# mLSTM denominators summed in blocks on VectorE, and products taken ahead of a weight split

## The chip, the cores and the metric

The kernel runs on one core of one Trainium2 chip. The metric is the device time of one execution in microseconds; lower is better. The time of the kernel before is the median of three runs. The profile is of one further execution, taken by the hardware profiler.

## What is computed

Two transformer blocks over 512 tokens of width 1024, in fp32 (the first block has 16 more tokens in front). The change touches one part of the first block's token mixer, an mLSTM with 4 heads of 128. Cut to what matters, per head, with t the query's and s the key's position:

```python
proj = rmsnorm(x) @ w_in                  # u, q, k, v, o, gates, ga, gb
s    = (q @ k.T) * exp(log_d - m_t)       # causal: 0 for s > t
num  = s @ v                              # numerator
den  = sum(s, axis=-1)                    # denominator
h    = num / maximum(abs(den), exp(-m_t))
h    = h * rsqrt(mean(h * h) + eps) * g_head * sigmoid(o)
```

The kernel takes all 528 tokens as one causal chunk, which gives the same result as the chunks of the reference.

## The kernel before

Every large matrix product is a row of units. A unit is one 128 x 1024 tile of weights against 528 (or 516) token columns, and is computed with three products (high x high, high x low, low x high) so as to keep fp32's precision. For each unit SyncE loads `raw`, ScalarE copies its high half to `whi` (`split_hi`, L392), VectorE subtracts to get `wlo` (`split_lo`, L967), TensorE runs 8 blocks of 6 matmuls (L1939), and VectorE scales the result out of PSUM. There is a ring of 4 weight slots; both splits are made two units ahead (`LOOK = 2`).

The first block's input projection is units 0 to 36. Units 21 to 36 (`U_GA` on) are the 16 gate tiles, followed by two GLU units and eight merge units. Other work is placed by hand between units, by the unit's number n, in a separate program for each engine; semaphores tie them together, and each engine goes through its own list in order. The mLSTM of head h takes four units. With k = (n - 20) mod 4, at h = (n - 20) div 4:

- k = 0: TensorE broadcasts the decay rows to PSUM banks 4 to 7 (`mlstm_broadcast`, L2144). ScalarE copies and exponentiates them (`mlstm_weights`, L523; after the second operation it posts `bc_done`) and makes the decay weights `Wm` in five blocks of keys, with GpSimd adding the causal mask on the diagonal blocks; it then posts `w_ready`.
- k = 1: TensorE computes the scores into banks 4 to 7 once `bc_done` is posted (`mlstm_scores`, L2158). VectorE multiplies them with `Wm` in place (`mlstm_probs`, L1225) and posts `p_ready`.
- k = 2: TensorE multiplies `Wm` by the values into banks 4 and 5, then by a matrix of ones into banks 6 and 7, which gives the denominator in every partition (`mlstm_values`, L2169); it posts `nd_mm`. ScalarE waits for that and evacuates the denominator's square, the numerator and its square (`mlstm_num`, L546). VectorE takes the maximum (`mlstm_den`, L1235).
- k = 3: TensorE sums the numerator's squares over the partitions (`mlstm_norm`, L2182). VectorE and ScalarE normalise and split the output (`mlstm_out`, L1243 and L554).

`Wm` holds keys j*128 to j*128+127 in block j, and only the queries from j*128 on: 528, 400, 272, 144 and 16 columns, at the offsets `S_OFF`. ScalarE and GpSimd also make a convolution for the next head in the units listed in `CONV_AT`, which are k = 1 and k = 2 of heads 0 to 2: ScalarE four scaled copies (L512, L516), GpSimd three additions, ScalarE a sigmoid (L521), GpSimd a multiply. On ScalarE those copies come after the sigmoid of the gate tile and, for k = 2, after `mlstm_num`.

On VectorE the list for one n is: split the low half of unit n + 2; wait for unit n; evacuate it; then the mLSTM part for this k. The transposed values of the last quarter are also made on TensorE behind unit 23, in banks 6 and 7, after `densq_ready`.

Of the kernel before, what the change touches and what calls it, by code (L numbers as in the profile page):

```python
# [23 lines left out]
P = 128  # L24
# [3 lines left out]
T1 = SEQ + META  # L28
HALF = T1 // 2
# [9 lines left out]
HEADS1 = 4  # L39
# [8 lines left out]
LOOK = 2  # L48
# [107 lines left out]
def build(nc, w_units, x_t, cols_in, consts_in, sel_in, ssm_b_in, ssm_c_in, alibi_in, dil_in, out):  # L156
# [58 lines left out]
    Wm = at("w_mlstm", [1360], Zu)  # L215
# [70 lines left out]
    def sem(name):  # L286
        if name not in sems:
            sems[name] = nc.alloc_semaphore(name)
        return sems[name]
# [31 lines left out]
    def late(slot):  # L321
        return PS[:, 2 * slot:2 * slot + 2, :].rearrange("p a b -> p (a b)")[:, SEQ // 2:SEQ // 2 + TW]
# [17 lines left out]
    with block as block:  # L340
# [612 lines left out]
        def _(dve):  # L953
# [16 lines left out]
            def tt(o, a, b, op, s=None):  # L970
                Dv.do(v.tensor_tensor(o, a, b, op), s)  # L971
# [10 lines left out]
            def rstd(norm, n):  # L982

                shape = (lambda t: two(t[:, 0:n])) if n != SEQ else (lambda t: t[:, 0:SEQ])
                sums = PS[:, 4:6, 0:n // 2] if n != SEQ else PS[:, 4, :]
                u = {2: U_FFN}.get(norm)
                if norm < 5:
                    dve.wait_ge(sem("stat_part"), PRE.index(norm) + 1)
                    Dv.do(v.tensor_copy(shape(sq[1]), sums), sem("part_copied"))
                if u is not None:  # L990
                    split_lo(u + 3)
                if u is not None:
                    split_lo(u + 4)
                dve.wait_ge(sem("rsqrt_ready"), norm + 1)
                newton_sums(sums, sum_weight(norm), shape(acc), shape(sq[0]), shape(rs), sem("rs_ready"))
                Dv.fence()
# [228 lines left out]
            def mlstm_probs(h):  # L1225
# [4 lines left out]
                for j, (bank, c) in {1: (5, 0), 2: (4, 0), 3: (4, 272), 4: (4, 416)}.items():  # L1230
                    k = min(P, S_LEN[j])
                    w = Wm[0:k, S_OFF[j]:S_OFF[j] + S_LEN[j]]
                    stt(w, PS[0:k, bank, c:c + S_LEN[j]], sc, w, M, M, sem("p_ready") if j == 4 else None)

            def mlstm_den(h):  # L1235

                dve.wait_ge(sem("densq_ready"), h + 1)
                Dv.fence()
                tt(acc[:, :], acc[:, :], sq[1][:, :], ALU.max, sem("den_used"))
                Dv.fence()  # L1240
                ts(acc[:, :], acc[:, :], EPS, 1e-36, M, A_)
# [18 lines left out]
            for n in range(U_GLU):  # L1260
                turned = E_AFTER.index(n - 1) if n - 1 in E_AFTER else None
                if turned:
                    rotate(turned, 0, True)
                    rotate(turned, 1, False)
                if n - 2 not in E_AFTER and turned != 0:
                    split_lo(n + LOOK)
                if n == 0:
                    rstd(0, T1)
                dve.wait_ge(unit_done, n + 1)
                s = n % 2  # L1270
                if n < U_GATES:
                    if n >= 2:
                        dve.wait_ge(sem("u_turned"), n - 1)
                    tt(sq[n % 2][:, :].rearrange("p (s b c) -> p b c s", s=STEP, b=2),
                       pair(s).rearrange("p b (c s) -> p b c s", s=STEP),
                       two(rs[:, :]).rearrange("p b (c s) -> p b c s", s=STEP), M, evacuated)
                elif n == U_GATES:
                    dve.wait_ge(sem("u_turned"), CT)
                    tt(two(sq[0][0:4, :]), PS[0:4, 2 * s:2 * s + 2, 0:HALF], two(rs[0:4, :]), M)
                    tt(two(acc[0:4, :]), PS[32:36, 2 * s:2 * s + 2, 0:HALF], two(rs[32:36, :]), M, evacuated)  # L1280
                elif n < U_V:
                    if n == U_K:
                        dve.wait_ge(sem("c_ready"), STEP + 1)
                    tt(two(qk[:, n - U_Q, :]), pair(s), two(rs[:, :]), M, evacuated)
                elif n < U_O:
                    j = n - U_V
                    if j == 2:
                        Dv.fence()
                    if j == 3:
                        dve.wait_ge(sem("vt_mm"), 1)  # L1290
                    tt(two(vT[j][:, :]), pair(s), two(rs[:, :]), M, evacuated)
                elif n < U_GA:
                    tt(og[:, n - U_O, T0:T1], late(s), rs[:, T0:T1], M, evacuated)
                    if n == Y_AFTER[-1] + 1:
                        for j in range(CT):
                            dve.wait_ge(sem("ya_hi"), j + 1)
                            tt(yalo[:, j, :], ya[:, j, :], f32(yahi[:, j, :]), S_, sem("ya_lo"))
                else:
                    if n == U_GA + 11:
                        dve.wait_ge(sem("qk_ready"), 2 * HEADS1)  # L1300
                    tt(G[:, n - U_GA, T0:T1], late(s), rs[:, T0:T1], M, evacuated)
                if turned == 0:
                    split_lo(n + LOOK)
                    rotate(turned, 0, True)
                    rotate(turned, 1, False)
                if n - 2 in E_AFTER:
                    split_lo(n + LOOK)
                    rotate(E_AFTER.index(n - 2), 1, True)
                if n == 0:
                    step_sizes()  # L1310
                if n == 1:
                    discretise_1()
                    discretise_2()
                    discretise_3()
                    b_step(0)
                if n == 2:
                    b_step(1)
                if n == 3:
                    b_step(2)
                    b_step(3)  # L1320
                if n == U_GATES:
                    gate_inputs()
                if n == U_GATES + 1:
                    gate_rows()
                if n in E_AFTER:
                    rotate(E_AFTER.index(n), 0, False)
                if n >= U_GA - 1:
                    h, k = divmod(n - (U_GA - 1), 4)
                    if h < HEADS1:
                        (lambda h: None, mlstm_probs, mlstm_den, mlstm_out)[k](h)  # L1330


            for n in range(U_GLU, U_MERGE):
# [592 lines left out]
        def _(pe):  # L1926
# [87 lines left out]
            def halves(s, b0=None):  # L2014
                b = 2 * (s % 2) if b0 is None else b0
                return [(PS[:, b + h, 0:HALF], HALF * h, HALF) for h in range(2)]
# [151 lines left out]

            def mlstm_values(h):  # L2169
                pe.wait_ge(sem("p_ready"), h + 1)  # L2170
                for b, lhs in ((4, lambda j: vs[:, j, P * h:P * h + P]), (6, lambda j: ones)):
                    for k in range(2):
                        js = [j for j in range(5) if P * j < HALF * (k + 1)]
                        for j in js:
                            t0 = max(P * j, HALF * k)
                            n = HALF * (k + 1) - t0
                            o = S_OFF[j] + t0 - P * j
                            ins = mm(PS[:, b + k, t0 - HALF * k:HALF], lhs(j), Wm[:, o:o + n], start=(j == 0),
                                     stop=(j == js[-1]), skip_group_check=True)
                ins.then_inc(sem("nd_mm"), 1)  # L2180

            def mlstm_norm(h):  # L2182
                pe.wait_ge(sem("numsq_ready"), h + 1)
# [14 lines left out]
            for n in range(U_GLU):  # L2198
                if n == 0:
                    pe.wait_ge(sem("w0_lo"), 1)  # L2200
                    unit(n, 0, hhi, hlo, halves(n), sem("h1_lo"), after=first_after)
                    continue
                begin(n)
                if n == 1:
                    unit(n, 0, hhi, hlo, halves(n), after=lambda b: parts_sum(0, T1) if b == 0 else None)
                else:
                    unit(n, 0, hhi, hlo, halves(n) if n < U_O else late_halves(n))
                if 1 <= n <= CT:
                    turn_tokens(n - 1)
                if n in B_AFTER:  # L2210
                    b_transposes(B_AFTER.index(n))
                if n == GATE_AFTER:
                    gate_transposes()
                if n == K_AFTER:
                    ssm_kernel()
                if n in Y_AFTER:
                    ssm_out(Y_AFTER.index(n))
                if n in E_AFTER:
                    ssm_in(E_AFTER.index(n))
                if n in VT_AFTER:  # L2220
                    v_transposes(VT_AFTER.index(n))
                if n >= U_GA - 1:
                    h, k = divmod(n - (U_GA - 1), 4)
                    if h < HEADS1:
                        (mlstm_broadcast, mlstm_scores, mlstm_values, mlstm_norm)[k](h)
# [464 lines left out]
```

## Time and profile before

| | us |
|---|---|
| median of 3 runs | 1450.04 |
| lowest and highest | 1449.85 and 1450.05 |
| profiled execution | 1451.67 |
| span of its instructions | 1449.9 |
| TensorE matmuls busy | 1425.1 |
| TensorE weight loads busy | 1229.5 |
| VectorE busy | 844.1 |
| ScalarE busy | 606.9 |
| GpSimd busy | 305.1 |

Busy times are sums over the span, and TensorE's are modelled, since its matmuls are pipelined. The stage that the change touches lies between about 180 and 335 us of the span. All times "at" a point below are microseconds from the start of the span.

### The profile page before, as it was taken

To read this page: it belongs to the slowest core of one execution; us is meant where nothing else is said; L and a number is where in the kernel's file an instruction comes from. 1 tells how busy PE (TensorE), PEld (TensorE's weight loads), DVE (VectorE), ACT (ScalarE), POOL (GpSimd) and SP (SyncE) were. 2 spreads that over 40 slices of the span, in tenths; PEclk is the share of its full clock that TensorE was granted. 3 is DMA by queue.
4 is the path that set the end of the run, shared out by engine and by line. 5 is a ranking of instruction groups with operands and counts; after the bars stand their busy time and mean duration, and the time that the engine had idled before them with its cause. 6 is when DMAs were issued, how large, how long until landed. Compare 5 with 4: busy or idle time off the path is not lost.

```text
span 1449.9 us, 23195 instructions
## 1 busy us (share of the span) xinstructions
PE 1425.1 (98%) x9151; PEld 1229.5 (85%) x9151; DVE 844.1 (58%) x1267; ACT 606.9 (42%) x924; POOL 305.1 (21%) x287
## 2 busy tenths in 40 slices
PE   8999999999999999999999999999999999999999
PEld 7999999999998988998998777767678888888887
DVE  6888554457465543554355637898877534344355
ACT  6552577643343321222124445666645314233230
POOL 2660333300115621560364000002103000000000
PEclk9999999999999999999999999999999999999999
DMA  5212111223312322323233132101133323323321
GB/s 206 74 60 76 58 59 66 67 86 138 109 64 73 102 101 88 101 87 101 88 102 126 64 104 73 59 29 59 44 117 117 102 88 102 102 87 103 100 93 68
DMA packets 35846, 128.30 MB, mean 88 GB/s; under 512 B 4084, under 2 KB 4468, under 8 KB 35632
## 3 DMA queue, kind: packets, MB, share of 16 engines
q1 hardware_dynamic: 34608, 122.18, 25.5%
q10 hardware_dynamic: 864, 4.33, 0.8%
q8 instruction: 63, 1.03, 0.3%
q0 software_dynamic: 288, 0.57, 0.1%
q14 instruction: 23, 0.19, 0.0%
HBM read 124.92 MB, written 2.10 MB: 88 GB/s over the span
## 4 chain that ended last, share of the span: by engine, by line
PE 70%; DVE 11%; ACT 8%; POOL 7%; issue 2%; DMA 0%; ACTq 0%; DVEq 0%; SPq 0%; POOLq 0%
PE ps L1939 59%; PE ps L2345 3%; DVE w_lo L967 2%; POOL gate_conv L1757 2%; POOL conv_tmp L1860 2%; ACT w_hi L392 2%; DVE rot L971 2%; POOL phase_tmp L1757 1%; PE ps L2464 1%; PE ps L2441 1%; PE ps L2403 1%; ACT conv_tap L516 1%; DVE rot L1223 1%; POOL gate_conv L1857 1%; PE ps L2454 1%
## 5 line engine op out<-in xcount | busy, mean ns | idle before, releaser
L967 DVE TENSOR_TENSOR w_lo<-w_raw,w_hi 128x1024 fp32r<-128x1024 f32 (+2 forms) x225 | 294.1, 1309 | 168.1 <-ACT w_hi L392 167.1
L1939 PE MATMUL ps<-h_hi,w_hi 128*128 128x512 f32 (+3 forms) x1168 | 332.6, 334 | 5.1 <-DMA consts<-consts 2.2
L1939 PE MATMUL ps<-h_hi,w_lo 128*128 128x512 f32 (+3 forms) x1168 | 321.7, 325 | 0.0
L1939 PE MATMUL ps<-h_lo,w_hi 128*128 128x512 f32 (+3 forms) x1168 | 321.6, 324 | 0.0
L392 ACT ACTIVATE w_hi<-w_raw 128x1024 fp32r<-128x1024 f32 (+2 forms) x226 | 231.0, 1032 | 171.8 <-PE ps L1939 166.2
L1939 PEld LDWEIGHTS ps<-h_hi,w_hi 128*128 128x128 f32 x1168 | 196.8, 189 | 34.4 <-issue 11.7
L1939 PEld LDWEIGHTS ps<-h_lo,w_hi 128*128 128x128 f32 x1168 | 196.7, 189 | 19.7 <-issue 2.9
L1939 PEld LDWEIGHTS ps<-h_hi,w_lo 128*128 128x128 f32 x1168 | 196.4, 189 | 17.9
L1939 PE MATMUL ps<-f_hi,w_hi 128*128 128x256 f32 (+1 forms) x488 | 129.6, 319 | 0.0
L1939 PE MATMUL ps<-f_hi,w_lo 128*128 128x256 f32 (+1 forms) x488 | 129.6, 319 | 0.0
L1939 PE MATMUL ps<-f_lo,w_hi 128*128 128x256 f32 (+1 forms) x488 | 129.5, 319 | 0.0
L1939 PE MATMUL ps<-mlp_lo,w_hi 128*128 128x512 f32 (+1 forms) x264 | 101.1, 383 | 0.0
L1939 PE MATMUL ps<-mlp_hi,w_hi 128*128 128x512 f32 (+1 forms) x264 | 101.1, 383 | 0.0
L1939 PE MATMUL ps<-mlp_hi,w_lo 128*128 128x512 f32 (+1 forms) x264 | 101.1, 383 | 0.0
L1939 PEld LDWEIGHTS ps<-f_hi,w_hi 128*128 128x128 f32 x488 | 82.3, 188 | 7.9 <-DVE w_lo L967 0.4
L971 DVE TENSOR_TENSOR y_sum<-y_sum,ps 128x512 f32<-128x512 f32 (+2 forms) x40 | 27.0, 674 | 105.4 <-PE ps L1939 105.4
L1939 PEld LDWEIGHTS ps<-f_hi,w_lo 128*128 128x128 f32 x488 | 80.9, 188 | 6.7
L1939 PEld LDWEIGHTS ps<-f_lo,w_hi 128*128 128x128 f32 x488 | 80.9, 188 | 6.0
L1857 POOL TENSOR_SCALAR gate_conv<-gate_pad,cols 128x512 f32<-128x512 f32 x22 | 28.1, 1276 | 201.3 <-DVE gate_pad L971 201.3
L1939 PE MATMUL ps<-ffn_hi,w_hi 128*128 128x512 f32 (+1 forms) x170 | 65.6, 386 | 2.8 <-DVE ffn_lo L971 2.1
L1939 PE MATMUL ps<-ffn_lo,w_hi 128*128 128x512 f32 (+1 forms) x170 | 65.0, 382 | 0.0
L1939 PE MATMUL ps<-ffn_hi,w_lo 128*128 128x512 f32 (+1 forms) x170 | 64.9, 382 | 0.0
(381 smaller groups left out, 2235.6 us busy)
## 6 DMA issues: line engine op xcount, KB each, us to landing
w_raw<-w_units SPq DMA_DIRECT2D x227, 512.0 KB, 3.3
x<-x_t ACTq DMA_DIRECT2D x1, 2112.0 KB, 8.5
out<-out_tile SPq DMA_DIRECT2D x7, 256.0 KB, 2.0
x<-x_t ACTq DMA_DIRECT2D x3, 528.0 KB, 9.0
x<-x_t ACTq DMA_DIRECT2D x2, 264.0 KB, 4.5
consts<-consts SPq DMA_DIRECT2D x1, 320.0 KB, 6.7
b_step<-ssm_b SPq DMA_DIRECT2D x1, 256.0 KB, 10.3
c_step<-ssm_c SPq DMA_DIRECT2D x1, 256.0 KB, 11.0
```

The costliest lines, as they stand in the source:

```text
L392: A.do(dn.activation(whi[:, s % RING, 0:w], raw[:, s % RING, 0:w], ACT.Copy), hi_ready)
L516: A.do(dn.activation(tap[k % 3][:, 0:T1 - k], src[:, 0:T1 - k], ACT.Identity, scale=col("w_qk", 8 * (3 - k) + m)), sem("tap_ready"))
L967: Dv.do(v.tensor_tensor(wlo[:, s % RING, 0:w], raw[:, s % RING, 0:w], f32(whi[:, s % RING, 0:w]), ALU.subtract), lo_ready)
L971: Dv.do(v.tensor_tensor(o, a, b, op), s)
L1223: Dv.do(v.tensor_tensor_scan(w[:, g, :], decay, w[:, g, :], start, M, A_))
L1757: Po.do(g.tensor_tensor(o, a, b, op), s)
L1857: Po.do(g.tensor_scalar(dst[:, :], src[:, META:META + SEQ], w[0], w[3], M, A_))
L1860: Po.do(g.tensor_scalar(ctmp[:, :], src[:, META + k:META + k + SEQ], w[k], 0.0, M, A_))
L1939: ins = mm(o, wt[:, s % RING, w], xt[:, kx, c0:c0 + n], start=(b == 0 and a == 0), stop=(b == len(blocks) - 1 and a == 2))
L2345: ins = mm(PS[:, banks[t], :], xt[:, k, P * t:P * t + P], wt[:, s % RING, b * SEQ:b * SEQ + SEQ], start=(k == 0 and xt is h2hi and wt is w ...
L2403: mm(PS[:, qk_unit(i, w) % 2, :], blk64, sq[w][:, 0:SEQ], start=True, stop=True).then_inc(sem("qstat_mm"), 1)
L2441: ins = mm(PS[:, 2 + 3 * hh + bank, c:c + w], qa[i % 2][r, P * t:P * t + P], ka[i % 2][r, 0:w], start=False, stop=True, skip_group_check=T ...
```

## The change

In `mlstm_values` the product with ones is left out. VectorE adds blocks 1 to 4 of `Wm` for the same query into one tile (`mlstm_key_sums`, in `sq[0]`). TensorE's new `mlstm_key_sums` multiplies ones by the first 128 columns of block 0, waits for VectorE, and multiplies ones by the 400 remaining columns; it stands inside the next projection unit, behind its fourth block of eight, and posts `nd_mm`. On VectorE the sum tile holds block 0 plus the later blocks from column 128 on. For k = 1 the multiplication `mlstm_probs` now comes right behind the evacuation, ahead of the split of unit n + 2, and the block sums behind that split. `mlstm_den` moves from the end of k = 2 to k = 3, behind that unit's split and ahead of its evacuation. ScalarE's and GpSimd's programs are unchanged.

```diff
+            def mlstm_key_sums(h):
+                for j in range(1, 5):
+                    k, q = min(P, S_LEN[j]), slice(P * j, T1)
+                    Dv.fence()
+                    tt(sq[0][0:k, q], Wm[0:k, P:T1] if j == 1 else sq[0][0:k, q], Wm[0:k, S_OFF[j]:S_OFF[j] + S_LEN[j]], A_,
+                       sem("w_summed") if j == 4 else None)
...
-                if n - 2 not in E_AFTER and turned != 0:
+                h, k = divmod(n - (U_GA - 1), 4)
+                weighs = n >= U_GA - 1 and h < HEADS1 and k == 1
+                if n - 2 not in E_AFTER and turned != 0 and not weighs:
                     split_lo(n + LOOK)
                 if n == 0:
                     rstd(0, T1)
+                if n >= U_GA and h < HEADS1 and k == 3:
+                    mlstm_den(h)
                 dve.wait_ge(unit_done, n + 1)
...
+                if weighs:
+                    mlstm_probs(h)
+                    split_lo(n + LOOK)
+                    mlstm_key_sums(h)
...
-                        (lambda h: None, mlstm_probs, mlstm_den, mlstm_out)[k](h)
+                        (lambda h: None, lambda h: None, lambda h: None, mlstm_out)[k](h)
...
             def mlstm_values(h):
                 pe.wait_ge(sem("p_ready"), h + 1)
-                for b, lhs in ((4, lambda j: vs[:, j, P * h:P * h + P]), (6, lambda j: ones)):
-                    for k in range(2):
...
+                for k in range(2):
...
+                        mm(PS[:, 4 + k, t0 - HALF * k:HALF], vs[:, j, P * h:P * h + P], Wm[:, o:o + n], start=(j == 0),
+                           stop=(j == js[-1]), skip_group_check=True)
+
+            def mlstm_key_sums(h):
+                mm(PS[:, 6, 0:P], ones, Wm[:, 0:P], start=True, stop=True, skip_group_check=True)
+                pe.wait_ge(sem("w_summed"), h + 1)
+                mm(PS[:, 6, P:HALF], ones, sq[0][:, P:HALF], start=False, stop=True, skip_group_check=True)
+                mm(PS[:, 7, 0:HALF], ones, sq[0][:, HALF:T1], start=True, stop=True).then_inc(sem("nd_mm"), 1)
...
-                    unit(n, 0, hhi, hlo, halves(n) if n < U_O else late_halves(n))
+                    h, k = divmod(n - (U_GA - 1), 4)
+                    sums = (lambda b: mlstm_key_sums(h) if b == 3 else None) if n >= U_GA and h < HEADS1 and k == 3 else None
+                    unit(n, 0, hhi, hlo, halves(n) if n < U_O else late_halves(n), after=sums)
```

## Rows read from the trace of the kernel before

**Rows 1.** Page, part 1: busy us (share of the span) and instructions of each engine.

```profile
PE 1425.1 (98%) x9151; PEld 1229.5 (85%) x9151; DVE 844.1 (58%) x1267; ACT 606.9 (42%) x924; POOL 305.1 (21%) x287
```

**Rows 2.** Stretch table: length, busy PE, PEld, DVE, ACT, POOL, PE clock, DMA share, GB/s.

```profile
228.88:262.78 33.90, 33.30 (x249) 31.24 (x249) 16.49 (x22) 23.33 (x38) 13.22 (x13) 1.00 0.18 62
```

**Rows 3.** Chain that ended last, 234 to 262: start us, us, engine, tile and line.

```profile
239.69 1.52 DVE w_lo L967
...
241.21 0.62 DVE gates L971
...
252.17 0.62 ACT sq L529
...
260.31 0.70 DVE gates L971
```

**Rows 4.** Timeline, TensorE, heads 1 and 2: start us, us, instructions merged (xcount) [idle before].

```profile
228.88 2.88 PE L2178 MATMUL ps<-w_mlstm,v_tok 128*128 128x264 f32 x16
231.60 2.86 PE L2178 MATMUL ps<-w_mlstm,consts 128*128 128x264 f32 x16
234.30 0.48 PE L1939 MATMUL ps<-h_hi,w_hi 128*128 128x256 f32 x2
...
240.10 1.05 PE L2185 MATMUL ps<-sq,consts 128*128 128x264 f32 x4
240.79 0.59 PE L1939 MATMUL ps<-h_hi,w_hi 128*128 128x256 f32 x2
...
253.71 1.05 PE L2162 MATMUL ps<-qk 128*128 128x264 f32 x4
...
256.21 0.50 PE L1939 MATMUL ps<-h_hi,w_hi 128*128 128x256 f32 x2
...
262.78 2.88 PE L2178 MATMUL ps<-w_mlstm,v_tok 128*128 128x264 f32 x16 [0.60 <-DVE w_mlstm L980]
```

**Rows 5.** Timeline, ScalarE, VectorE and GpSimd, head 1, around the denominator's maximum.

```profile
234.54 0.59 ACT L550 ACTIVATE acc<-ps 128x528 f32<-128x528 f32 x1
234.71 1.34 POOL L1757 TENSOR_TENSOR qk<-conv,conv_tap 128x528 f32<-128x528 f32 x1 [0.91 <-ACT conv_tap L521]
235.16 1.45 DVE L971 TENSOR_TENSOR acc<-acc,sq 128x528 f32<-128x528 f32 x1 [1.73 <-ACT acc L550]
236.65 0.44 DVE L977 TENSOR_SCALAR acc<-acc 128x528 f32<-128x528 f32 x1
237.54 4.64 POOL L1757 TENSOR_TENSOR conv<-conv,conv_tap 128x527 f32<-128x527 f32 x3 [1.50 <-ACT conv_tap L516]
```

**Rows 6.** Timeline, TensorE, the value matmuls of head 0.

```profile
194.95 2.88 PE L2178 MATMUL ps<-w_mlstm,v_tok 128*128 128x264 f32 x16 [0.71 <-DVE w_mlstm L980]
```

**Rows 7.** Timeline, TensorE then VectorE, head 3 and the stages behind it.

```profile
296.67 2.88 PE L2178 MATMUL ps<-w_mlstm,v_tok 128*128 128x264 f32 x16 [0.59 <-DVE w_mlstm L980]
...
314.47 0.40 PE L1939 MATMUL ps<-ya_hi,w_hi 128*128 128x256 f32 x2
...
331.59 0.40 PE L1939 MATMUL ps<-ya_hi,w_hi 128*128 128x256 f32 x2
...
302.92 0.71 DVE L971 TENSOR_TENSOR acc<-acc,sq 128x528 f32<-128x528 f32 x1 [4.56 <-ACT acc L550]
...
304.87 1.22 DVE L967 TENSOR_TENSOR w_lo<-w_raw,w_hi 128x1024 fp32r<-128x1024 f32 x1 [0.77 <-ACT w_hi L392]
308.07 0.69 DVE L971 TENSOR_TENSOR gates<-ps,rs 128x516 f32<-128x516 f32 x1 [1.98 <-PE ps L1939]
...
317.95 0.69 DVE L971 TENSOR_TENSOR gates<-ps,rs 128x516 f32<-128x516 f32 x1
...
322.56 0.69 DVE L971 TENSOR_TENSOR y_a<-ya_hi,ya_lo 128x516 f32<-128x516 f32 x1
...
328.73 2.51 DVE L971 TENSOR_TENSOR ya_lo<-y_a,ya_hi 128x516 fp32r<-128x516 f32 x4
```

**Rows 8.** Waits of TensorE, whole span: total us, times, longest us; its longest single wait.

```profile
PE ps L1939 <- DMA consts<-consts: 2.2, 1, 2.2
```

More of the change, by code:

```diff
@@ L2170, in mlstm_values @@
                 pe.wait_ge(sem("p_ready"), h + 1)
-                for b, lhs in ((4, lambda j: vs[:, j, P * h:P * h + P]), (6, lambda j: ones)):
-                    for k in range(2):
[L2173 to L2180, printed above, removed]
+                for k in range(2):
+                    js = [j for j in range(5) if P * j < HALF * (k + 1)]
+                    for j in js:
+                        t0 = max(P * j, HALF * k)
+                        n = HALF * (k + 1) - t0
+                        o = S_OFF[j] + t0 - P * j
+                        mm(PS[:, 4 + k, t0 - HALF * k:HALF], vs[:, j, P * h:P * h + P], Wm[:, o:o + n], start=(j == 0),
[5 more added lines that the diff above has]
+                mm(PS[:, 7, 0:HALF], ones, sq[0][:, HALF:T1], start=True, stop=True).then_inc(sem("nd_mm"), 1)
             def mlstm_norm(h):
```

## Prediction

> **What bounds the kernel now.** I read the busy line first: TensorE 98% [rows 1]. That is an average, so I next took the table of stretches for the stage that the change touches, one mLSTM head of 33.90 us from one start of the value matmuls to the next: TensorE is busy for 33.30 of it at a granted clock of 1.00, ScalarE 23.3, VectorE 16.5 [rows 2]. By that table alone it is still TensorE. The chain of waits says otherwise. Over a whole head it never enters TensorE: it goes from ScalarE to VectorE and back, with a little GpSimd [rows 3]. The three periods between the four starts of the value matmuls (194.95, 228.88, 262.78, 296.67) are 33.93, 33.90 and 33.89 us [rows 4, 6, 7] although the first has an extra transpose on TensorE. A period that does not feel TensorE's work is set by something else.
>
> That something is ScalarE's order of work. After the denominators' ones-matmul it makes three evacuations (the denominator's square, the numerator, its square), then a convolution's taps, then the high half of the next weight unit; VectorE splits the low half [rows 3], evacuates a gate tile, and the normalisation goes back and forth until the decay rows of the next head are exponentiated (ScalarE's `sq`, 252.17 us + 0.61). From ScalarE's first evacuation at 234.54 [rows 5] this is 18.24 us. TensorE meets the chain at two places. At the scores it waits for that exponential (`bc_done`); before, it gets there at 253.71, 0.9 us late, so it waits for nothing [rows 4]. At the values it waits for VectorE's products, which stand behind a weight split and an evacuation; that costs the idle 0.71 us in head 0 and 0.60 in head 2 [rows 4, 6].
>
> **The change, part by part.** I call V the start of a head's value matmuls, N the end of its ones-matmuls (the start of the next projection matmul), B the moment `bc_done` is posted.
>
> *Ones-matmuls.* Removed: 8 matmuls of 1360 columns, 16 instructions, 231.60 to 234.30, 2.70 us a head [rows 4]. Added: 3 matmuls of 528 columns, 6 instructions. The nearest row is the norm's sum, 4 instructions of 264 columns in 0.69 us, 0.17 each [rows 4], so 6 cost at most 1.03; by columns of the removed ones it would be 1.05. Four of the six are narrower (128 and 136 columns), and if they cost 0.1 each it is 0.75. I take 0.90, with 0.7 to 1.1 as ends. TensorE's work falls by 1.8 us a head, 7.2 in all, only where it bounds.
>
> *Where N lies.* Before, N = V + 5.42 (228.88 to 234.30). Now the values take 2.72, then half a projection unit (240.10 - 234.30 = 5.80, half 2.90), then 0.90: N = V + 6.52. ScalarE, which used to find the sums ready, now idles for them, and behind that wait stand the taps, the weight split's high half and, through it, VectorE's whole share.
>
> *VectorE's block sums.* Four additions of 400, 272, 144 and 16 elements, some 1.2 us with their fences, run behind the weight split in the head's second iteration. TensorE asks for them more than 4 us later. Cover: VectorE is idle for half of the head [rows 2]. Cost nothing.
>
> *Products ahead of the split.* The products no longer stand behind the split and are there when the unit before the values ends. The idle time before the values (0.71 in head 0) goes. The delayed split feeds a unit that starts over 4 us after it. What is late next is B, below.
>
> *The denominator's maximum moved.* `mlstm_den` went from VectorE's idle time (it started at 235.16, with the next split only at 239.69) to behind that split and ahead of the evacuation, the sum of squares and all that follows. So its two instructions, 1.45 + 0.44 us, 1.89 by their starts [rows 5], now lie on the chain. In head 3, with GpSimd idle, the maximum takes 0.71 [rows 7]. First the rows: at 235.16 GpSimd was in the middle of a multiply (234.71 + 1.34); in its new place, 6.9 us after N, it meets the last of three additions, which began 3.2 after N and last 4.64, so until 7.8 [rows 5]. Same kind of overlap, so I take 1.89; the other end is 1.15.
>
> The Trainium skill (SBUF — State Buffer, the contention rule on the shared port pair) says that a VectorE instruction with two SBUF inputs and a GpSimd one that reads SBUF exclude each other for a whole instruction. The pair 1.45 against 0.71 agrees; by that rule the maximum would take about 1.6 here, and the sum would be half a microsecond more.
>
> *The new cycle.* N to B of the next head: 0.24 until ScalarE starts (234.30 to 234.54) + 18.24 + 1.89 = 20.37. B to V: TensorE now arrives early, so the scores start at B: 0.06 + 2.50 (253.71 to 256.21) + one unit 5.80 = 8.36 [rows 4]. The products need only 5.5 from B. Period: 6.52 + 20.37 + 8.36 = 35.25, against 33.90: **1.35 us longer a head**. TensorE needs 31.5 of it; it idles some 3 us at the scores and 0.7 at the broadcast.
>
> *Placing it.* Head 0 starts at 194.95 - 0.71 = 194.24. Three periods: 299.99 for head 3, which was 296.67 [rows 6, 7]: +3.32.
>
> *The tail.* Head 3 has no convolution behind it and GpSimd is idle. Before, N was at 296.67 + 5.42 = 302.09 and the split started 2.78 later (304.87), takes 1.22, and now den follows with 1.15: gate evacuation 5.15 after N. From that evacuation to the next is 9.88 (308.07 to 317.95), so 15.03 after N, done 15.7. TensorE needed 12.38 from N to the first GLU unit (302.09 to 314.47), now half a unit less, and reaches the second at 12.38 - 2.90 + 5.71 = 15.2: it waits 0.5. From 317.95 to the first `y_a` is 4.61, from there to the end of `ya_lo` (328.73 + 2.51 = 331.24) 8.68, less 0.18 of a wait that vanishes: 28.14 after N, 28.2 when TensorE sees it. TensorE would be there at 27.2, three stretches of 5.71 from 314.47 on and the wait [rows 7]. So it waits 1.0 again. The merge's second half starts at V + 6.52 + 28.19 = V + 34.71, against 34.92 before (296.67 to 331.59): -0.21. Everything behind that point is TensorE's own chain and moves as a whole: **3.32 - 0.21 = +3.1 us**.
>
> The profiled execution took 1451.67 us with a span of 1449.9; it becomes 1454.8. It stands 1.6 above the median of 1450.04, so the median becomes **1453.1**.
>
> Bounds: ones-matmuls ±0.2 four times, ±0.8; den 1.15 instead of 1.89 takes 2.2 off; unseen wake-up times ±0.7. The forecast's own range is 1450.3 to 1455.
>
> **The rivals.**
> *A, TensorE bounds.* If the busy share is right, its work counts: 4 x 1.8 = 7.2, and the idle 1.9 in front of the values (0.71, 0.60 and 0.59) goes: 1440.9. For it: 98% busy. Against it: the equal periods and the closed chain. The Trainium skill (Perfetto Trace Analysis, Identifying the Most-Contended Engine) says to work on the engine of highest occupancy first; by that rule this would be the outcome. Chance 0.08.
> *B, den stays hidden.* If VectorE finishes the maximum before the chain comes by, N to B is 18.5 and the period is 33.35: head 3 at 294.3, 2.4 earlier, minus 0.2 and the tail's den: about 1447. Only the order on VectorE speaks against it. It decides where the split is ready over 1.9 us later than den. Chance 0.09.
> *C, den on the chain but cheap.* GpSimd's additions end in time, the maximum takes 0.71 and the split 1.22 in place of 1.52: 3 x 1.05 less, 1450.0. Decided by whether GpSimd's third addition ends before 6.9 after N. Chance 0.20.
> *D, the clock falls (slower).* TensorE would idle 3 us in one piece three times. The longest wait of the trace is 2.2 us [rows 8], and the head's stretch shows a clock of 1.00 [rows 2]. If half a unit behind each wait ran at 1.2 instead of 2.4 GHz it would cost 3 x 2.9 = 8.7: 1461.8. It decides from a gap longer than any of before. Chance 0.08. The Trainium skill (TensorE: Matmul & The Clock Gate, Why this matters for your kernels) warns of idle gaps between bursts of matmuls; this trace can't show it.
> *E, the change doesn't do what it says*: TensorE waits inside the unit for the block sums. They are done over 4 us before; under 0.02, counted with the forecast.
>
> **How the numbers follow.** Forecast as worked out 0.55, A 0.08, B 0.09, C 0.20, D 0.08. Range: 1447.0 to 1456.0 takes in the forecast, C and most of B, and leaves A and D out. A measurement of this kernel can tell 0.2%, 2.9 us: 1447.1 and 1452.9. Faster: A, half of B: 0.13. Slower: D and somewhat over half of the forecast, which lies just over the line: 0.42. The rest, 0.45, is within.
>
> **What would show it.** Starts of the value matmuls 35.2 us apart (A: 31.5, B: 33.4); TensorE idle some 3 us before the scores of heads 1 to 3, released by ScalarE; no idle time before the values; VectorE's maximum between a split and a gate evacuation, 1.4 to 1.6 us long; the ones-matmuls in 0.9 us; two short waits of TensorE in the GLU and merge units; clock 1.00. A ones-matmul that ends earlier than 6.5 us after V, or a B that comes without den in front, would make the prediction wrong.

## The result, and the profile after

| | before | after |
|---|---|---|
| median, us | 1450.04 (1449.85 to 1450.05) | 1456.71 (1456.45 to 1458.07) |
| profiled execution, us | 1451.67 | 1456.45 |
| its span, us | 1449.9 | 1454.6 |
| its mean granted clock | 0.999 | 0.996 |

The ratio is 1.0049, with a 95% interval of 1.0035 to 1.0062: slower, by 6.7 us, where 3.1 had been forecast. The time lies 0.7 us above the range. The changed kernel is longer, so L1939 of before is L1955 here, the scores' L2162 is L2178, and the value matmuls' L2178 is L2193.

The busy line of the page, against [rows 1]:

```profile
PE 1421.8 (98%) x9111; PEld 1225.1 (84%) x9111; DVE 854.8 (59%) x1283; ACT 606.9 (42%) x924; POOL 305.9 (21%) x287
```

TensorE has 40 instructions and 3.3 us of busy time less (busy time at the lower clock counts in full), and the kernel is longer. The stretch table shows where. Its columns are those of [rows 2]; each row runs from the start of one head's value matmuls to the next.

```profile
192.47:229.54 37.07, 33.80 (x245) 31.25 (x244) 20.61 (x28) 24.98 (x41) 14.43 (x15) 0.95 0.20 67
229.54:266.53 36.99, 33.18 (x241) 30.59 (x240) 19.54 (x26) 23.25 (x38) 13.45 (x14) 0.95 0.17 56
266.53:301.93 35.40, 33.08 (x241) 31.20 (x240) 18.09 (x25) 21.08 (x34) 11.90 (x12) 0.95 0.14 49
```

Two things stand in it. A head takes 37.07, 36.99 and 35.40 us where it took 33.90. And the clock of the stretches is 0.95, where it was 1.00: a part of each head runs at 1.2 instead of 2.4 GHz.

The timeline of TensorE, against [rows 4, 6, 7]. First come the value matmuls and the ones-matmuls of head 0 with the unit behind them, then the broadcast, the scores and the values of head 1, then the scores of heads 2 and 3, and last the two waits in the GLU and merge units.

```profile
192.47 2.77 PE L2193 MATMUL ps<-w_mlstm,v_tok 128*128 128x264 f32 x16
...
198.05 0.38 PE L2197 MATMUL ps<-w_mlstm,consts 128*128 128x128 f32 x2
198.27 0.40 PE L2199 MATMUL ps<-sq,consts 128*128 128x136 f32 x2
198.50 0.61 PE L2200 MATMUL ps<-sq,consts 128*128 128x264 f32 x2
198.75 0.59 PE L1955 MATMUL ps<-h_hi,w_hi 128*128 128x256 f32 x2
...
219.44 1.87 PE L2178 MATMUL ps<-qk 128*128 128x264 f32 x4 [2.88 <-ACT sq L529]
221.10 2.71 PE L2181 MATMUL ps<-qk 128*128 128x400 f32 x8
223.74 0.50 PE L1955 MATMUL ps<-h_hi,w_hi 128*128 128x256 f32 x2
...
229.54 2.77 PE L2193 MATMUL ps<-w_mlstm,v_tok 128*128 128x264 f32 x16
...
256.51 1.40 PE L2178 MATMUL ps<-qk 128*128 128x264 f32 x4 [2.86 <-ACT sq L529]
257.70 3.10 PE L2181 MATMUL ps<-qk 128*128 128x400 f32 x8
...
293.50 1.16 PE L2178 MATMUL ps<-qk 128*128 128x264 f32 x4 [1.36 <-ACT sq L529]
294.50 1.68 PE L2181 MATMUL ps<-qk 128*128 128x400 f32 x8
...
324.32 0.48 PE L1955 MATMUL ps<-ya_hi,w_hi 128*128 128x256 f32 x2 [0.61 <-DVE gates L971]
...
336.29 0.50 PE L1955 MATMUL ps<-ya_hi,w_hi 128*128 128x256 f32 x2 [0.33 <-DVE ya_lo L971]
```

The idle time before the values is gone. TensorE idles before the scores instead, 2.88, 2.86 and 1.36 us, released by ScalarE's exponential. What had not been counted on is in the scores themselves: in head 1 they take 4.30 us (219.44 to 223.74), in [rows 4] 2.50. About 0.1 us of the difference belongs to the wait itself: at a clock of 1.00, scores that begin behind a wait take 2.60 (filler_free, below). The same table in steps of 2 us shows the granted clock (the third column from the end) around them:

```profile
220.00:222.00 2.00, 2.00 (x5) 1.36 (x5) 0.00 (x0) 1.69 (x7) 1.32 (x4) 0.50 0.52 207
222.00:224.00 2.00, 2.00 (x9) 1.33 (x9) 0.09 (x1) 1.98 (x5) 0.00 (x0) 0.71 0.00 0
224.00:226.00 2.00, 2.00 (x19) 2.00 (x19) 1.97 (x6) 1.99 (x4) 0.00 (x0) 1.00 0.00 0
...
258.00:260.00 2.00, 2.00 (x5) 1.11 (x5) 0.00 (x0) 1.67 (x7) 0.39 (x2) 0.50 0.02 8
...
286.00:288.00 2.00, 2.00 (x11) 2.00 (x11) 1.90 (x4) 0.00 (x0) 0.00 (x0) 0.50 0.00 0
```

In heads 1 and 2 the clock falls in the scores, right behind the idle time, and everything behind them is late by it. In head 3 it fell earlier, in the unit behind the broadcast (286 to 288), ahead of the idle time; that is why only 1.36 us of it is left. The scores take 2.61 us there, at full clock.

VectorE and ScalarE in head 0, against [rows 5]:

```profile
190.99 0.57 DVE L971 TENSOR_TENSOR sq<-w_mlstm 128x400 f32<-128x400 f32 x1
191.60 2.91 DVE L971 TENSOR_TENSOR sq<-sq,w_mlstm 128x272 f32<-128x272 f32 x3
...
204.31 1.51 DVE L967 TENSOR_TENSOR w_lo<-w_raw,w_hi 128x1024 fp32r<-128x1024 f32 x1 [8.07 <-ACT w_hi L392]
205.93 1.43 DVE L971 TENSOR_TENSOR acc<-acc,sq 128x528 f32<-128x528 f32 x1
207.39 0.43 DVE L977 TENSOR_SCALAR acc<-acc 128x528 f32<-128x528 f32 x1
207.74 0.69 DVE L971 TENSOR_TENSOR gates<-ps,rs 128x516 f32<-128x516 f32 x1
...
199.15 0.61 ACT L550 ACTIVATE acc<-ps 128x528 f32<-128x528 f32 x1 [1.70 <-PE ps L2200]
```

The maximum and the operation behind it (205.93, 207.39) lie without a gap between a weight split and the gate evacuation, which they hold back: from the start of the split to the start of the evacuation it is 3.43 us here (204.31 to 207.74) and 1.43 in den_early (below), where the maximum stands elsewhere, so the move puts 2.00 us in front of the evacuation. VectorE was idle for 8.07 us ahead of that split. ScalarE waits for the ones-matmuls, 1.70 us.

**Theory.** The chain is the one worked out ahead, 35.25 us a head, and the rest of the loss is the price of TensorE's clock, which falls behind the new idle time. The experiments also test its rivals: the long scores have another cause (their operands, their banks); the denominator or the half unit costs more than its term.

### The profile page after: what moved, and what is told of

It is laid out like the page before. It is cut to its first block, busy times and chain, and to the rows that moved or that the text cites. A ratio compares the mean times of both kernels' runs of the same rounds, so it can differ in the third digit from the quotient of the medians.

```text
span 1454.6 us, 23131 instructions
## 1 busy us (share of the span) xinstructions
PE 1421.8 (98%) x9111; PEld 1225.1 (84%) x9111; DVE 854.8 (59%) x1283; ACT 606.9 (42%) x924; POOL 305.9 (21%) x287
## 4 chain that ended last, share of the span: by engine, by line
PE 73%; DVE 12%; POOL 6%; ACT 6%; issue 2%; DMA 0%; DVEq 0%; ACTq 0%; SPq 0%; POOLq 0%
PE ps L1955 60%; PE ps L2367 3%; DVE w_lo L967 2%; POOL gate_conv L1773 2%; POOL conv_tmp L1876 2%; DVE rot L971 2%; POOL phase_tmp L1773 1%; PE ps L2486 1%; PE ps L2463 1%; ACT w_hi L392 1%; PE ps L2425 1%; DVE rot L1223 1%; POOL gate_conv L1873 1%; PE ps L2476 1%; PE ps L2193 1%
## 5 line engine op out<-in xcount | busy, mean ns | idle before, releaser
L1955 PE MATMUL ps<-h_hi,w_hi 128*128 128x512 f32 (+3 forms) x1168 | 333.1, 334 | 4.8 <-DMA consts<-consts 2.0
L1955 PE MATMUL ps<-h_hi,w_lo 128*128 128x512 f32 (+3 forms) x1168 | 321.5, 324 | 0.0
L1955 PE MATMUL ps<-h_lo,w_hi 128*128 128x512 f32 (+3 forms) x1168 | 321.4, 324 | 0.0
L1955 PEld LDWEIGHTS ps<-h_hi,w_hi 128*128 128x128 f32 x1168 | 197.1, 189 | 34.5 <-issue 11.7
L1955 PEld LDWEIGHTS ps<-h_lo,w_hi 128*128 128x128 f32 x1168 | 196.4, 189 | 19.8 <-issue 2.9
L1955 PEld LDWEIGHTS ps<-h_hi,w_lo 128*128 128x128 f32 x1168 | 196.3, 189 | 17.9
L1955 PE MATMUL ps<-f_hi,w_lo 128*128 128x256 f32 (+1 forms) x488 | 129.5, 319 | 0.0
L1955 PE MATMUL ps<-f_hi,w_hi 128*128 128x256 f32 (+1 forms) x488 | 129.5, 319 | 0.0
L1955 PE MATMUL ps<-f_lo,w_hi 128*128 128x256 f32 (+1 forms) x488 | 129.4, 319 | 0.0
L1955 PE MATMUL ps<-mlp_lo,w_hi 128*128 128x512 f32 (+1 forms) x264 | 101.0, 383 | 0.0
L1955 PE MATMUL ps<-mlp_hi,w_lo 128*128 128x512 f32 (+1 forms) x264 | 101.0, 383 | 0.0
L1955 PE MATMUL ps<-mlp_hi,w_hi 128*128 128x512 f32 (+1 forms) x264 | 101.0, 383 | 0.0
L1955 PEld LDWEIGHTS ps<-f_hi,w_hi 128*128 128x128 f32 x488 | 82.2, 188 | 7.9 <-DVE w_lo L967 0.4
L1955 PEld LDWEIGHTS ps<-f_hi,w_lo 128*128 128x128 f32 x488 | 80.9, 188 | 6.7
L1955 PEld LDWEIGHTS ps<-f_lo,w_hi 128*128 128x128 f32 x488 | 80.8, 188 | 6.0
L1955 PE MATMUL ps<-ffn_hi,w_hi 128*128 128x512 f32 (+1 forms) x170 | 65.6, 386 | 2.8 <-DVE ffn_lo L971 2.1
L1955 PE MATMUL ps<-ffn_lo,w_hi 128*128 128x512 f32 (+1 forms) x170 | 64.9, 382 | 0.0
L1955 PE MATMUL ps<-ffn_hi,w_lo 128*128 128x512 f32 (+1 forms) x170 | 64.9, 382 | 0.0
```

Source lines behind the costliest of these rows:

```text
L1955: ins = mm(o, wt[:, s % RING, w], xt[:, kx, c0:c0 + n], start=(b == 0 and a == 0), stop=(b == len(blocks) - 1 and a == 2))
```

## The experiments

The kernel before ran beside each group of these, at 1450.41 us (1450.03 to 1452.28) beside filler10, den_early, order_only and sums_behind_values, and at 1450.29 us (1449.87 to 1452.16) beside filler_free, den_early_filler and sums_behind_den_late.

**filler10.** TensorE is kept busy ahead of the scores of heads 1 to 3 (the extra matmuls' results are not used):

```diff
+                if n >= U_GA - 1 and 0 < (n - (U_GA - 1)) // 4 < HEADS1 and (n - (U_GA - 1)) % 4 == 1:
+                    pe.wait_ge(evacuated, n)
+                    for _ in range(10):
+                        mm(PS[:, 2 * ((n + 1) % 2), 0:P], ones, ones, start=True, stop=True)
```

> The changed kernel, and between the projection unit and the scores of heads 1 to 3 TensorE does ten extra matmuls of ones by ones (128 columns) into the PSUM bank that the next unit overwrites; nothing uses them. In the changed kernel TensorE idles 2.9 us there, the granted clock falls to 0.50 just behind, and the scores take 4.3 and 4.2 us instead of 2.5. Theory (the fallen clock costs time of its own): ten such matmuls take some 2.3 us and fit in the gap, so the chain between the engines is not delayed; the clock stays at 1.00, the scores take 2.5 again, the starts of the value matmuls are 35.3 us apart in all three periods, and the time falls by 3.3 to 3.6 us, from 1456.7 to about 1453.2. Rival (the record of the clock is a symptom, the time is set by the chain alone): no gain, 1456.7 or slightly more.

Measured: 1460.08 us (1458.36 to 1461.66), ratio 1.0068 [1.0051, 1.0085]; the periods are 37.07 and 37.08 us. The experiment missed, since it brought a wait of its own: the evacuation that the extra matmuls need stands behind a weight split on VectorE. TensorE's timeline in head 1:

```profile
219.15 2.50 PE L2247 MATMUL ps<-consts 128*128 128x128 f32 x20 [2.33 <-DVE gates L971]
221.48 1.06 PE L2178 MATMUL ps<-qk 128*128 128x264 f32 x4
```

The scores begin 1.8 us later than in the changed kernel (28.75 us behind the start of head 0's values, against 26.97), and what they gain (2.5 us instead of 4.3) is spent. In head 3, whose scores had lost nothing, the period grows by 1.7 us. One thing follows all the same: the scores at full clock take 2.5 us in this code too, so their length is no matter of operands or banks. And in heads 2 and 3 the clock was 0.53 and 0.50 in the unit behind the broadcast (248 to 250 and 286 to 288), before the idle time, which took it up.

**filler_free.** The same without the wait: the extra matmuls write unused columns of the bank that the unit ahead of the scores owns anyway.

```diff
                 begin(n)
+                if n > U_GA and (n - (U_GA - 1)) // 4 < HEADS1 and (n - (U_GA - 1)) % 4 == 1:
+                    for _ in range(9):
+                        mm(PS[:, 2 * (n % 2), 0:P], ones, ones, start=True, stop=True)
```

> The changed kernel, with nine extra matmuls of 128x128 ones in front of the projection unit ahead of the scores of heads 1 to 3 (into the unused first columns of that unit's own bank, so no wait is added). They take about 2.1 us (0.233 us each, from the filler10 run) of the 2.9 us that TensorE idles before the scores. Theory (the chain of waits is 35.3 us a head and the rest of the loss is TensorE's clock falling behind the idle time): the idle before the scores shrinks to about 0.8 us, the scores take 2.5 to 2.6 us in all heads instead of 4.3 and 4.2, the starts of the value matmuls lie 35.3 us apart, and the kernel takes about 1453.1 us, 3.6 less than the changed kernel. Rival 1 (the 4.3 us of the scores come from something else, their operands or banks): scores stay at 4.2 to 4.3 us, periods 37, 1456.7 us. Rival 2 (the clock falls anyway, as the first filler run showed in the unit behind the broadcast): a fall there is absorbed by the idle time only as far as that is still left, so periods of 36 to 36.5 us and about 1455 to 1456 us.

Measured: 1454.04 us (1453.90 to 1455.35), ratio 1.0027 [1.0016, 1.0038]: 2.7 us less than the changed kernel, by adding 27 matmuls of no use. Each against the kernel before that ran beside it, the loss falls from 6.7 to 3.75 us. The periods are 35.40, 35.85 and 35.40 us. The scores of heads 1 and 3 and the extra matmuls of head 2, on TensorE's timeline:

```profile
219.81 1.16 PE L2178 MATMUL ps<-qk 128*128 128x264 f32 x4 [0.85 <-ACT sq L529]
220.80 1.68 PE L2181 MATMUL ps<-qk 128*128 128x400 f32 x8
222.41 0.51 PE L1955 MATMUL ps<-h_hi,w_hi 128*128 128x256 f32 x2
...
246.37 3.23 PE L2226 MATMUL ps<-consts 128*128 128x128 f32 x18
...
291.06 1.16 PE L2178 MATMUL ps<-qk 128*128 128x264 f32 x4 [0.85 <-ACT sq L529]
```

The idle time is 0.85 us and the scores take 2.60. In head 2 the clock fell once, behind the broadcast (the extra matmuls take 3.23 us there and 2.27 in the other two); little idle time was left to take it up, so 0.45 us of it came through. The theory holds, and in one head its rival 2 is seen beside it.

**den_early.** The maximum goes back to VectorE's idle time:

```diff
-                if n >= U_GA and h < HEADS1 and k == 3:
-                    mlstm_den(h)
...
-                        (lambda h: None, lambda h: None, lambda h: None, mlstm_out)[k](h)
+                        (lambda h: None, lambda h: None, mlstm_den, mlstm_out)[k](h)
```

> The changed kernel, but VectorE takes the denominator's maximum at its old place, at the end of k = 2, ahead of the split of k = 3. Theory (the maximum behind the split put 1.8 us on the chain of ScalarE and VectorE, and the long gap made the clock fall): the period falls from 35.3 to 33.5 us, TensorE's gap ahead of the scores from 2.9 to about 1.1 us, the clock stays at 1.00, and the time is about 1447. Rival (the place of the ones-matmul inside the unit is what costs, through ScalarE's wait): 1453 or more, the maximum was hidden anyway.

Measured: 1448.69 us (1446.05 to 1450.99), ratio 0.9986 [0.9977, 0.9996]; periods 33.38, 33.41 and 35.08 us. VectorE's split and gate evacuation in head 0, without the maximum between them:

```profile
204.42 1.50 DVE L967 TENSOR_TENSOR w_lo<-w_raw,w_hi 128x1024 fp32r<-128x1024 f32 x1 [3.35 <-ACT w_hi L392]
205.85 0.68 DVE L971 TENSOR_TENSOR gates<-ps,rs 128x516 f32<-128x516 f32 x1
```

The first two periods are the expected 33.5. The third has a fall of the clock:

```profile
217.54 1.16 PE L2176 MATMUL ps<-qk 128*128 128x264 f32 x4 [1.33 <-ACT sq L529]
218.54 1.68 PE L2179 MATMUL ps<-qk 128*128 128x400 f32 x8
...
250.93 1.16 PE L2176 MATMUL ps<-qk 128*128 128x264 f32 x4 [1.88 <-ACT sq L529]
251.93 1.68 PE L2179 MATMUL ps<-qk 128*128 128x400 f32 x8
...
284.35 2.12 PE L2176 MATMUL ps<-qk 128*128 128x264 f32 x4 [1.88 <-ACT sq L529]
286.26 2.45 PE L2179 MATMUL ps<-qk 128*128 128x400 f32 x8
```

Two waits of the same 1.88 us, and the clock falls behind only one of them. The ten executions say the same by their times and mean clocks:

```
1446.05 1446.14 1446.24   clock 1.000
1447.78 1448.13           clock 0.998, 0.999
1449.25 1449.41           clock 0.997
1450.76 1450.90 1450.99   clock 0.996
```

There are four steps about 1.6 us apart. Read as none, one, two or three falls in an execution, the lowest step is this kernel's time without them. Only the execution at 1447.78 was profiled, and it has one fall.

**den_early_filler.** Both together, with five extra matmuls a head:

```diff
-                if n >= U_GA and h < HEADS1 and k == 3:
-                    mlstm_den(h)
...
+                if n > U_GA and (n - (U_GA - 1)) // 4 < HEADS1 and (n - (U_GA - 1)) % 4 == 1:
+                    for _ in range(5):
+                        mm(PS[:, 2 * (n % 2), 0:P], ones, ones, start=True, stop=True)
```

> The changed kernel with the denominator's maximum back in its old place on VectorE, plus five of the same extra matmuls (about 1.2 us) in front of the unit ahead of the scores of heads 1 to 3, where the den_early run idled 1.33 to 1.88 us. Theory (the steps of about 1.6 us among the times of den_early are falls of the clock behind those idle times): idle of 0.1 to 0.7 us is left, every execution shows a clock of 1.000 and all times are near 1446.1 us, the lowest step of den_early. Rival (the steps have another cause, or come from the broadcast): times still spread over 1446 to 1451 us at clocks of 0.996 to 1.000.

Measured: 1446.06 us (1445.96 to 1447.52), ratio 0.9972 [0.9961, 0.9984]. Six of seven executions lie within 0.25 us of each other, at a clock of 1.000 (one of them 0.999); all periods are 33.38 to 33.40 us. TensorE idles 0.21, 0.78 and 0.77 us before the scores. Fifteen matmuls of no use take 2.6 us off the median, and the steps are gone but for one execution, 1447.52 at a clock of 0.998. So the steps were, in the main, falls of the clock behind the idle time. What lowered the clock in that one execution is not known, since it was not profiled; the kernel before has such executions too (1451.68 to 1452.28 at 0.999). Beside filler_free this also prices the maximum's move with the clock nearly out of it: 1454.04 - 1446.06 = 8.0 us. Of that 6.5 lie in the three periods; less the 0.45 of the fall in head 2, that is 2.0 a head. Another 0.2 lies ahead of head 0's values and 1.3 behind head 3's.

**order_only.** The kernel before with one part of the change: the products ahead of the weight split.

```diff
-                if n - 2 not in E_AFTER and turned != 0:
+                h, k = divmod(n - (U_GA - 1), 4)
+                weighs = n >= U_GA - 1 and h < HEADS1 and k == 1
+                if n - 2 not in E_AFTER and turned != 0 and not weighs:
                     split_lo(n + LOOK)
...
+                if weighs:
+                    mlstm_probs(h)
+                    split_lo(n + LOOK)
...
-                        (lambda h: None, mlstm_probs, mlstm_den, mlstm_out)[k](h)
+                        (lambda h: None, lambda h: None, mlstm_den, mlstm_out)[k](h)
```

> The kernel before, with one part of the change alone: VectorE multiplies the products ahead of the weight split of k = 1. Denominators are as before, with eight ones-matmuls behind the values. Theory (before, the period of 33.9 us was closed by ScalarE and VectorE, through the products behind the split): the idle time in front of the values goes, 0.85 us in head 0 and 0.75 a head later; TensorE's own work, 33.15 us, sets the period; about 3 us faster, 1447. Rival (TensorE's busy share already is the bound, and the wait comes back elsewhere): within 1 us of 1450.0.

Measured: 1447.24 us (1446.92 to 1448.68), ratio 0.9978 [0.9969, 0.9988]; periods 33.58, 33.04 and 33.03 us, no wait before values or scores. This part alone gains 3.2 us, and with the waits gone TensorE's own work sets the period.

**sums_behind_values.** VectorE's block sums and the three narrow ones-matmuls, but these right behind the value matmuls, and the maximum in its old place:

```diff
-                    sums = (lambda b: mlstm_key_sums(h) if b == 3 else None) if n >= U_GA and h < HEADS1 and k == 3 else None
-                    unit(n, 0, hhi, hlo, halves(n) if n < U_O else late_halves(n), after=sums)
+                    unit(n, 0, hhi, hlo, halves(n) if n < U_O else late_halves(n))
...
-                        (mlstm_broadcast, mlstm_scores, mlstm_values, mlstm_norm)[k](h)
+                        (mlstm_broadcast, mlstm_scores, lambda h: (mlstm_values(h), mlstm_key_sums(h)), mlstm_norm)[k](h)
...
-                if n >= U_GA and h < HEADS1 and k == 3:
-                    mlstm_den(h)
...
-                        (lambda h: None, lambda h: None, lambda h: None, mlstm_out)[k](h)
+                        (lambda h: None, lambda h: None, mlstm_den, mlstm_out)[k](h)
```

> The changed kernel with two parts moved: the three ones-matmuls stand right behind the value matmuls, ahead of the next unit, and the denominator's maximum is at its old place. Products ahead of the split and block sums on VectorE stay. Theory: the ones-matmuls end 3.4 us behind the start of the values instead of 6.3; ScalarE gets to its evacuations some 14 us after the decay exponential and 18.3 us later makes the next, so the period is about 32.4 us, near TensorE's own 31.2; TensorE's gaps stay under 1.5 us and the clock at 1.00; time about 1441. Rival (VectorE's block sums are late there, 11.2 us after the decay exponential in the changed kernel, and TensorE waits for them): the period is 0.5 to 1 us longer a head, 1443 to 1445.

Measured: 1441.87 us (1441.69 to 1442.26), ratio 0.9940 [0.9924, 0.9957]; periods 31.77, 32.09 and 32.20 us, clock 1.000. This version beats both kernels: 8.5 us below before, 14.8 below the changed one. VectorE in head 1, after the products:

```profile
222.15 1.23 DVE L967 TENSOR_TENSOR w_lo<-w_raw,w_hi 128x1024 fp32r<-128x1024 f32 x1 [1.08 <-ACT w_hi L392]
223.42 0.57 DVE L971 TENSOR_TENSOR sq<-w_mlstm 128x400 f32<-128x400 f32 x1
224.02 2.90 DVE L971 TENSOR_TENSOR sq<-sq,w_mlstm 128x272 f32<-128x272 f32 x3
...
227.99 0.68 DVE L971 TENSOR_TENSOR gates<-ps,rs 128x516 f32<-128x516 f32 x1
...
228.69 0.64 ACT L627 ACTIVATE gates<-gates 128x516 f32<-128x516 f32 x1 [2.51 <-DVE gates L971]
229.77 0.59 ACT L550 ACTIVATE acc<-ps 128x528 f32<-128x528 f32 x1
```

The sums are ready when TensorE asks (it starts them at 227.01 and 227.32, with no wait), but ScalarE comes to its evacuation only at 229.77: it waited 2.51 us for a gate tile that VectorE evacuates behind the block sums. Here the block sums lie on the way.

**sums_behind_den_late.** The same, but with the maximum in its late place. Against sums_behind_values:

```diff
+                if n >= U_GA and h < HEADS1 and k == 3:
+                    mlstm_den(h)
...
-                        (lambda h: None, lambda h: None, mlstm_den, mlstm_out)[k](h)
+                        (lambda h: None, lambda h: None, lambda h: None, mlstm_out)[k](h)
```

> The changed kernel with the maximum left in its late place behind VectorE's split, but the three ones-matmuls right behind the value matmuls instead of half a projection unit later. Separates the two shifts of the changed kernel. Theory (half a unit, 2.9 us, and the maximum, 1.8 us, add up on the chain): against sums_behind_values (period 32.0 us, bound partly by TensorE, 31.4 us of work) the chain has up to 1.8 us more, so 33.4 to 33.8 us from one start of the value matmuls to the next, TensorE idle 1.5 to 2 us before the scores, 1447 us without a fall of the clock and up to 1452 with three. Rival (the maximum is free once the sums come early): 32.0 us and 1441.9 us.

Measured: 1447.86 us (1447.51 to 1449.44), ratio 0.9985 [0.9975, 0.9994]. The scores begin at 217.74, 251.97 and 286.21, so the chain is 34.23 and 34.24 us a head. The periods of the values are 33.59, 35.92 and 32.55: in head 2 the scores came after 2.71 us of idle and took 4.29 us. Against sums_behind_values, whose scores lie 31.99 and 32.21 us apart, the late maximum costs 2.0 to 2.2 us on the chain and 6.0 us in all. The fall in head 2 does not reach the chain, since the scores of head 3 come 34.24 us later all the same. The chain is 0.4 us a head above the upper end of the expected 33.4 to 33.8. The maximum costs 2.0 where 1.8 was taken: from the split to the gate evacuation it is 3.45 us here and 1.44 in sums_behind_values. The other half of the expectation, that half a unit adds its 2.9 us to this, did not hold: with it the period is 35.40 (filler_free) instead of 34.23, 1.2 more.

## Why the prediction was wrong

**What bounds the kernel: right.** TensorE lost work and the kernel did not get shorter; beside a TensorE that was busy for 98% of the span, order_only gained 3.2 us by the order of VectorE's work alone. Rival A is refuted.

**The period: right.** From the start of the scores to the start of the values the three heads take 10.10, 10.02 and 8.43 us, and in filler_free at full clock 8.42. So the falls put 1.68, 1.60 and 0 us into the periods; without them these are 35.39, 35.39 and 35.40 us, where 35.25 was worked out. The first period's terms, with the forecast's in brackets: the ones-matmuls 0.70 (0.90), so N = V + 6.28 (6.52); N to B 20.64 (20.37), of which ScalarE's start is 0.40 after N (0.24) and the maximum 2.00 (1.89), with its 1.43 us met by GpSimd's additions as argued, so neither B nor C came about; B to V 8.47 with the fall out (8.36), 0.1 more because of the wait in front of the scores. The errors of -0.24, +0.27 and +0.11 us cancel in part and leave 0.14; that they do is luck. In head 3 the maximum put 1.3 us in front of the gate evacuation (2.43 from the split to it, against 1.14 in den_early), where 1.15 was forecast.

**The block sums: mis-sized, at no cost.** Said to be 1.2 us, they take 3.5 (0.57 + 2.91) while GpSimd convolves. The cover held: ScalarE still waits 1.70 us for the ones-matmuls behind them. In sums_behind_values, where that wait is gone, the gate tile behind the sums comes last.

**The tail: right in kind.** Two short waits, 0.61 and 0.33 us (0.5 and 1.0); from V of head 3 to the merge's second half 34.36 us (34.71).

**The step that failed: D, kept out of the forecast and out of the range.** The forecast itself said that TensorE would idle some 3 us three times, longer than any wait of before, and left the clock at 1.00. In its sum that is the 2.50 of the scores in "B to V", taken from a stretch without a wait. Behind the idle time they took 4.30 and 4.21 us. The clock fell three times: it cost 1.7 us in head 1 and 1.6 in head 2, and in head 3 it fell ahead of the idle time, which took it up whole. That is 3.3 us. Against the traces the account closes: forecast 1454.8 for the profiled execution, less 1.6 (below), plus 3.3, less 0.35 for the tail and 0.2 for an earlier head 0, plus 0.4 for the periods, gives 1456.35; measured 1456.45. filler_free shows the cause by itself: fill the idle time, and the scores run at full clock and 2.7 us come back.

This account is of the one profiled execution. The five executions of the changed kernel do not order by their mean clock (1456.45 at 0.996, 1456.71 at 0.998, 1458.07 at 0.996), so that each of them lost the same 3.3 us to falls is not shown.

The price was wrong too, 2.9 us a gap where 1.6 to 1.7 were measured. And the trace of before could show it, against what the prediction says. Beside [rows 8] and the clock of one head it holds a fall of its own. TensorE's timeline and the stretch table of before:

```profile
115.46 0.48 PE L1939 MATMUL ps<-h_hi,w_hi 128*128 128x264 f32 x2 [1.79 <-DVE qk L971]
```

```profile
114.00:116.00 2.00, 0.54 (x4) 0.57 (x5) 2.00 (x4) 2.00 (x3) 0.00 (x0) 1.00 0.16 23
116.00:118.00 2.00, 2.00 (x15) 2.00 (x14) 1.93 (x4) 0.64 (x1) 0.00 (x0) 0.75 0.67 240
118.00:120.00 2.00, 2.00 (x11) 2.00 (x10) 1.93 (x5) 0.00 (x0) 0.00 (x0) 0.50 0.77 260
120.00:122.00 2.00, 2.00 (x17) 2.00 (x16) 0.75 (x1) 0.00 (x0) 0.00 (x0) 0.90 0.14 20
```

Behind a wait of 1.79 us the clock fell; from 116 to 122 us that costs 2 x 0.25 + 2 x 0.5 + 2 x 0.1 = 1.7 us. It also accounts for the 1.6 us by which that execution stood above its median. At the same place and behind the same 1.79 us wait the profiled execution of after shows 1.00, and head 0 comes 1.6 us earlier for it. These rows held both the price of a fall and the fact that one can follow 1.8 us of idle, though behind the longest wait of before, 2.19 us at 8.45, the clock stayed at 1.00. Three gaps of 3 us at 1.7 each would have been 5.1 on top of 1453.1, 1458.2; with some of them absorbed the measured 1456.7 lies between, and such a forecast would have said slower.

The Trainium skill (TensorE: Matmul & The Clock Gate, Why this matters for your kernels) warns of idle gaps between bursts of matmuls. The runs agree with the warning; the gaps behind which the clock fell here (1.79, 1.88, 2.71, 2.86, 2.88 us) all lie below the bound that the page gives, and there the measurement decides.

**What the parts are worth.** The products ahead of the split gain 3.2 us (order_only). The block sums and narrow ones-matmuls half a unit late bring that to 4.2 at best (1446.06 against 1450.29, den_early_filler), where right behind the values they bring it to 8.5. The late maximum costs 8.0 us with the idle time filled, and without the filling the falls come on top, 2.7 more.

## What to carry to other kernels

When a forecast lets TensorE idle where it did not before, the idle time has a second price: look in the trace for the longest waits, read the granted clock in steps of 2 us behind each, and add what a fall costs there. An operation that an engine does in idle time is free only where it stands; the same maximum, moved behind a split that the chain waits for, cost 2 us a head, and 1.3 in the last. Where a profiled execution stands above the median, the rows that make the difference are worth finding before anything is predicted.

## What was not expected of the hardware

- The clock does not fall behind every gap of one length. Behind 1.88 us it stayed in head 2 and fell in head 3 of den_early; behind 1.79 us it fell in before and not in after; behind 2.19 us it stayed in before. What decides between them stays open.
- It also fell in the unit behind the broadcast, after waits of 0.95 to 0.96 us and eight matmul instructions of four rows in 1.1 us (284 to 288 us in after, 248 to 252 and 284 to 290 in filler10, 246 to 252 in filler_free). It did not do so each time: behind the same wait it stayed in head 2 of after and in head 3 of filler_free. Which of the two matters was not tried. Where that wait was absent (den_early, den_early_filler, order_only and both kernels with the sums behind the values) the unit behind the broadcast kept its pace.
- A fall makes the work it lies in about 1.5 to 1.7 us longer: 1.68 and 1.60 in the scores of after, 1.5 in the unit behind its third broadcast (8.58 us from the broadcast to the end of that unit, against 7.08 in head 2), 1.6 in the projection unit at 116 us of before. The kernel's time feels it only where no idle time behind takes it up. The mean clock of an execution goes down with the time in den_early (1.000, 0.998, 0.997, 0.996), but not in after.
- Four additions of 400, 272, 144 and 16 elements take 3.5 us with GpSimd busy and 1.56 with it idle (head 3: 0.58 + 0.98). The 1.43 us maximum takes 0.71 there. Among the ones-matmuls, an instruction of 128 columns took 0.11 us and one of 264 columns 0.125: half the columns saved little.
